# A transformer block with a routed mixture of experts on eight cores: weight conversions, modulation chunks and routing rearranged

## The diff under test

There are 18 conversions and 14 direct experts instead of 24 and 8; DIRECT lists the latter. Expert 1 is loaded behind the gate, the later direct ones in two pieces of 768 KB instead of four of 384 KB, one piece per turn at most. The w_ada chunks 6 and 7 move behind the gate, into two buffers of their own. The gate handles its last 512 tokens in units of 256, so 14 tiles of w_o are inside it instead of 12. Routing runs in chunks of 5, 5, 4 and 2 tiles. The reciprocal root of the second norm moves from ScalarE and VectorE to GpSimd (an addition and a power of -0.5). The overflow lists are fetched at turn 1, and ScalarE no longer waits for them ahead of turn 0.

```diff
-NPC = 24
+NPC = 18
...
-        DIRECT = (0, 13, 16, 18, 21, 23, 26, 29)
+        DIRECT = (0, 1, 11, 13, 15, 16, 18, 20, 21, 23, 25, 26, 28, 30)
         PRE = [s for s in range(NE) if s not in DIRECT]
         assert len(PRE) == NPC
         SEQ = list(range(11)) + list(range(NE, NE + NST)) + list(range(11, NE))
         NS = NE + NST
-        NPIECE_W = 4
+        NPIECE_W = 2
...
-        MSW = [m.rearrange("p (k n) -> p k n", n=512) for m in (mslot, mslot1)]
+        MSL = [mslot, mslot1] * 3 + [rg(20480, 4096), rg(28672, 4096)]
+        MSW = [m.rearrange("p (k n) -> p k n", n=512) for m in MSL]
+        MSB = [6, 7] * 3 + [4, 5]
...
-        M2_CX = {(0, 1): 0, (1, 0): 1, (1, 3): 2, (2, 2): 3, (3, 1): 4}
-        M2_B = {1: 5, 6: 6, 11: 7}
+        M2_CX = {(0, 2): 0, (1, 1): 1, (2, 0): 2, (2, 3): 3, (3, 2): 4}
+        M2_B = {4: 5}
...
-        CHK = ((0, 6), (6, 6), (12, 4))
+        CHK = ((0, 5), (5, 5), (10, 4), (14, 2))
+        NQ = len(CHK)
...
-        WO_BANK = [4] * 12 + [0, 2, 4, 0]
+        cmw = rg(O_LG, 480, F32).rearrange("p (j n) -> p j n", n=32)
+
+        WO_BANK = [4] * 14 + [0, 2]
 
         def chunk_of(t):
-            return min(t // 6, 2)
-
-        WO_AT = {9: 0, 11: 1, 13: 2, 15: 3, 17: 4, 19: 5, 21: 6, 23: 7, 24: 8, 26: 9, 28: 10, 30: 11}
+            return [q for q in range(NQ) if CHK[q][0] <= t][-1]
+
+        GU = [(oc, t0, n) for t0, n in ((0, 512), (512, 512), (1024, 512), (1536, 256), (1792, 256)) for oc in range(8)]
+        NGU = len(GU)
+
+        def units_for(t):
+            return max(i for i, u in enumerate(GU) if u[1] <= t * 128) + 1
+
+        WO_AT = {10: 0, 12: 1, 14: 2, 16: 3, 18: 4, 20: 5, 22: 6, 24: 7, 26: 8, 28: 9, 30: 10, 32: 11, 35: 12, 38: 13}
+        WOF_AT = {0: 0, 1: 1, 3: 2, 4: 3, 6: 4, 7: 5, 8: 6, 9: 7}
         NPIECE = 10
 
         def behind_gate():
             row = None
             sq = None
             router = []
-            piece = NPIECE
-            for i in range(32):
+            q, piece = -1, NPIECE
+            for i in range(NGU):
                 yield "gb", i
-                if i < 8:
-                    yield "wof", i
+                if i in WOF_AT:
+                    yield "wof", WOF_AT[i]
                 if piece < NPIECE:
-                    yield "rt", (0, piece)
+                    yield "rt", (q, piece)
                     piece += 1
                 if router:
                     t = router.pop(0)
                     yield "lg", t
-                    if t == 5:
-                        piece = 0
+                    if t in (4, 9):
+                        q, piece = q + 1, 0
                 if sq is not None:
                     yield "sq", sq
                     sq = None
@@ -308,19 +318,24 @@
                         yield "tr", row
                         router.append(row)
                     row = sq = t
-                if i in (10, 14, 18, 22, 26):
+                if i in (4, 10, 15, 20, 25, 30):
                     yield "pc", i
+            yield "early", 0
+            yield from (("row", 13), ("wo", 14), ("tr", 13), ("sq", 14))
             while piece < NPIECE:
-                yield "rt", (0, piece)
+                yield "rt", (q, piece)
                 piece += 1
-            yield "early", 0
-            yield from (("row", 11), ("wo", 12), ("tr", 11), ("sq", 12), ("wo", 13), ("lg", 11), ("row", 12), ("sq", 13),
-                        ("rt", (1, 0)), ("rt", (1, 1)), ("tr", 12), ("wo", 14), ("row", 13), ("sq", 14),
-                        ("rt", (1, 2)), ("rt", (1, 3)), ("lg", 12), ("tr", 13), ("wo", 15), ("row", 14), ("sq", 15),
-                        ("rt", (1, 4)), ("rt", (1, 5)), ("rt", (1, 6)), ("lg", 13), ("tr", 14), ("row", 15), ("lg", 14),
-                        ("rt", (1, 7)), ("rt", (1, 8)), ("rt", (1, 9)), ("tr", 15), ("lg", 15))
-            for piece in range(NPIECE):
-                yield "rt", (2, piece)
+            yield from (("wo", 15), ("lg", 13), ("row", 14), ("sq", 15), ("rt", (2, 0)), ("rt", (2, 1)), ("tr", 14), ("row", 15), ("rt", (2, 2)),
+                        ("rt", (2, 3)), ("lg", 14), ("tr", 15), ("rt", (2, 4)), ("rt", (2, 5)), ("rt", (2, 6)), ("lg", 15))
+            for p in range(7, NPIECE):
+                yield "rt", (2, p)
+            for p in range(NPIECE):
+                yield "rt", (3, p)
+                if p == 6:
+                    yield "m2", 6
+                    yield "m2", 7
+            yield "m2e", 6
+            yield "m2e", 7
...
-            if SEQ[j] in PRE or SEQ[j] >= NE:
+            if SEQ[j] in PRE:
                 LOADS_AT.setdefault((j - NB) * 28 // (NS - 1 - NB), []).append(j)
+        OV_AT = {2: (11,), 5: (12,)}
+        assert SEQ[11] == NE and SEQ[12] == NE + 1
         PIECES_AT = {}
         for j in range(NB, NS):
             if SEQ[j] not in PRE and SEQ[j] < NE:
                 for i in range(NPIECE_W):
                     s0 = j - NB + 1 + i
-                    while len(PIECES_AT.get(s0, ())) >= 2:
+                    while s0 in PIECES_AT:
                         s0 += 1
                     PIECES_AT.setdefault(s0, []).append((j, i))
...
             def mod2(n):
-                bk = 6 + n % 2
+                bk = MSB[n]
                 e.wait_ge(*ms_ready(n))
                 if n < 2:
                     e.wait_ge(a_kv, 5 + n)
-                elif n == 7:
-                    e.wait_ge(v_pre, 4)
+                elif n < 6:
+                    e.wait_ge(v_m2, n - 1)
                 else:
-                    e.wait_ge(v_m2, n - 1)
+                    e.wait_ge(v_wo, 28)
                 if 2 <= n < 6:
                     for j in range(4):
-                        ins = rows8(ps[bk][:, 2 * j:2 * j + 2], MSW[n % 2], j * 128, 128, lambda k: scb[:, k, :])
+                        ins = rows8(ps[bk][:, 2 * j:2 * j + 2], MSW[n], j * 128, 128, lambda k: scb[:, k, :])
                 else:
                     for k in range(8):
-                        ins = e.matmul(ps[bk][:], lhsT=scb[:, k, 0:1].to_broadcast([128, 128]), rhs=MSW[n % 2][:, k, :], start=k == 0, stop=k == 7)
+                        ins = e.matmul(ps[bk][:], lhsT=scb[:, k, 0:1].to_broadcast([128, 128]), rhs=MSW[n][:, k, :], start=k == 0, stop=k == 7)
                 ins.then_inc(p_md, 1)
...
-                    e.wait_ge(a_wq, 2 * t + 1)
-                    e.activation(out=rstd2[:, t:t + 1], in_=ss2[:, t:t + 1], func=AF.Sqrt, bias=EPS).then_inc(a_wq, 1)
                 elif what == "row":
                     t = arg
-                    e.wait_ge(v_rw, t + 1)
+                    e.wait_ge(g_rw, 2 * t + 2)
...
-            e.wait_ge(v_ov, 1)
...
-                elif what == "sq":
-                    t = arg
-                    e.wait_ge(a_wq, 2 * t + 2)
-                    e.reciprocal(out=rstd2[:, t:t + 1], in_=rstd2[:, t:t + 1]).then_inc(v_rw, 1)
...
+                elif what == "m2e":
+                    mod2(arg)
...
-            e.wait_ge(p_rp, 6)
-            precast(1)
             e.wait_ge(p_rp, 9)
             win_load(2, W_CX1)
+            e.wait_ge(p_rp, 12)
             precast(1)
-            e.wait_ge(p_rp, 13)
-            precast(1)
-            e.wait_ge(p_rp, 16)
+            e.wait_ge(p_rp, 15)
             m2_load(0)
+            e.wait_ge(p_rp, 17)
             precast(1)
             e.wait_ge(p_rp, 20)
             win_load(0, W_B)
             e.wait_ge(v_rp, 20)
             m2_load(1)
-            precast(1)
+            r0 = expert_of(0) * 128
+            e.dma_start(out=wx[0], in_=wmoe_d[r0:r0 + 128, :]).then_inc(d_wx[0], 16)
             e.wait_ge(p_md, md_m2(0))
             m2_load(2)
-            r0 = expert_of(0) * 128
-            e.dma_start(out=wx[0], in_=wmoe_d[r0:r0 + 128, :]).then_inc(d_wx[0], 16)
             e.wait_ge(p_md, md_m2(1))
             m2_load(3)
             precast(1)
@@ -1305,18 +1316,13 @@
             e.dma_start(out=WSr[1], in_=wa_d).then_inc(d_ws[1], 16)
             e.wait_ge(p_md, md_m2(2))
             m2_load(4)
-            precast(1)
+            win_load(3, W_GA0)
             e.wait_ge(p_md, md_m2(3))
             m2_load(5)
-            win_load(3, W_GA0)
-            e.wait_ge(p_md, md_m2(4))
-            m2_load(6)
             precast(1)
             e.wait_ge(p_cx, 32)
             win_load(2, W_GA1)
-            e.wait_ge(p_md, md_m2(5))
-            m2_load(7)
-            e.wait_ge(p_b, 8)
+            e.wait_ge(p_b, 6)
             precast(1)
...
-                if i in (0, 4, 7, 10, 13, 17, 20, 23, 26, 29):
+                if i in (2, 6, 10, 14, 19, 23, 28):
...
+                elif what == "sq":
+                    t = arg
+                    e.wait_ge(a_wq, t + 1)
+                    e.tensor_scalar(out=rstd2[:, t:t + 1], in0=ss2[:, t:t + 1], scalar1=1e-6, scalar2=None, op0=ALU.add).then_inc(g_rw, 1)
+                    e.wait_ge(g_rw, 2 * t + 1)
```

(84 more changed lines are left out.)

18 lines of the change are left out of this document (9 added, 9 removed).

## The program it belongs to

```python
def hierarchical_moe(h, w_group, b_group, w_router, b_router, w_up, w_down):
...
    g_prob = jax.nn.softmax((t @ w_group + b_group).astype(jnp.float32), axis=-1)   # (n, N_GROUPS)
    p_g, g_idx = lax.top_k(g_prob, 1)                                                # (n, 1)
...
    top_p, top_i = lax.top_k(jax.nn.softmax(e_sel, axis=-1), TOP_K)
    gate = p_g * top_p / jnp.sum(top_p, axis=-1, keepdims=True)                      # (n, TOP_K)
...
    for e in range(N_EXPERTS):
        a, u = jnp.split(t @ w_up[e], 2, axis=-1)
        y = y + combine[:, e:e + 1] * ((jax.nn.silu(a) * u) @ w_down[e])
...
        mod = (jax.nn.silu(c) @ w_ada[l] + b_ada[l])[:, None, :]           # (B, 1, 6D)
        sh1, sc1, g1, sh2, sc2, g2 = jnp.split(mod, N_MOD, axis=-1)
...
        h = modulate(rmsnorm(x, norm1_g[l]), sh1, sc1)
        x = x + g1 * token_mixer_latent(h, k_ctx, v_ctx, cos, sin, w_in[l], w_conv[l], b_conv[l],
                                        w_a[l], w_b[l], sink[l], w_o[l])
...
        h = modulate(rmsnorm(x, norm2_g[l]), sh2, sc2)
        x = x + g2 * hierarchical_moe(h, w_group[l], b_group[l], w_router[l], b_router[l], w_up[l], w_down[l])
...
    return rmsnorm(x, final_g)
```

## The kernel as it stood

| what | before |
|---|---|
| time, median of 3 | 1126.91 us (1120.9 to 1128.65) |
| the profiled execution | 1130.25 us, span 1128.6 us (slowest core, 7) |
| spans of the eight cores | 1094.3 to 1128.6 us |
| mean granted clock, by core | 0.849 to 0.864 |
| PE / DVE / ACT / POOL busy | 728.7 / 530.0 / 394.3 / 348.5 us |
| w_cast<-wmoe | 24 issues of 1536.0 KB, 34.2 us to landing |
| s_B<-w_cast | 24 issues of 1536.0 KB, 63.7 us to landing on the SyncE queue |
| s_B<-wmoe direct | 28 pieces of 384.0 KB and one of 1536.0 KB |
| s_B<-wada | 12 issues of 1024.0 KB, 36.3 us to landing |

### Profiler output for the unedited kernel

The page is one execution under the profiler, slowest core; times in us unless marked ns, Lnnn a source line. Parts: engine busy times, 40 slices in busy tenths (PEclk is TensorE's granted clock), DMA queues, the critical chain, the costliest instruction groups (busy, mean ns, idle before and its releaser), DMA issues. The chain is left out here.

```text
span 1128.6 us, 15346 instructions; the slowest of 8 cores (1094.3 to 1128.6 us)
## 1 busy us (share of the span) xinstructions
PE 728.7 (65%) x5004; PEld 416.8 (37%) x5004; DVE 530.0 (47%) x1000; ACT 394.3 (35%) x710; POOL 348.5 (31%) x328
## 2 busy tenths in 40 slices
PE   0368845847399999818999930474667575778600
PEld 0234422313145555303444410353545444556400
DVE  0158622324168888814335434442444334455534
ACT  0356311211056666302777640221222222223243
POOL 4000100000035555300000236453752558556500
PEclk9989977868699999869999975686898879789955
DMA  9979999999979999999999575599998789998679
GB/s 181 230 188 142 128 132 138 139 133 145 133 106 108 107 138 112 141 191 159 169 176 260 181 177 140 149 205 232 213 221 209 149 167 189 206 219 208 97 213 390
DMA packets 79714, 195.27 MB, mean 173 GB/s; under 512 B 15625, under 2 KB 16137, under 8 KB 75792
## 3 DMA queue, kind: packets, MB, share of 16 engines
q0 software_dynamic: 43552, 102.51, 65.0%
q1 hardware_dynamic: 32304, 84.19, 24.0%
q10 hardware_dynamic: 3776, 7.53, 2.6%
HBM read 242.51 MB, written 94.93 MB: 299 GB/s over the span
## 5 line engine op out<-in xcount | busy, mean ns | idle before, releaser
L368 PE MATMUL ps<-s_B 128*128 128x512 bf16 (+1 forms) x904 | 219.1, 394 | 28.7 <-DMA s_B<-win 23.7
L368 PEld LDWEIGHTS ps<-s_B 128*128 128x128 bf16 x904 | 87.0, 101 | 138.4 <-issue 54.8
L1386 POOL DMA_INDIRECT acc_rows<-s_B,s_slst x64 | 102.5, 1602 | 105.8 <-DVE s_B L1218 75.0
L653 PE MATMUL ps<-s_B 128*128 128x256 bf16 x1088 | 129.0, 278 | 7.2 <-ACT s_B L851 3.9
L851 ACT ACTIVATE s_B<-ps,s_B,s_A 128x256 bf16<-128x256 bf16 x136 | 65.7, 563 | 161.6 <-PE ps L639 147.6
L779 ACT ACTIVATE s_B<-ps 128x512 bf16<-128x512 f32 (+1 forms) x184 | 84.5, 536 | 103.6 <-PE ps L509 103.6
L653 PEld LDWEIGHTS ps<-s_B 128*128 128x128 bf16 x1088 | 107.7, 100 | 34.0 <-issue 17.4
L639 PE MATMUL ps<-s_identb,s_B 128*128 128x128 bf16 x544 | 46.9, 255 | 111.0 <-DMA s_B<-h_rows,s_slst 103.1
L1198 DVE TENSOR_SCALAR s_B<-ps,s_A,s_B 128x256 bf16<-128x256 bf16 x136 | 46.4, 403 | 107.0 <-PE ps L639 85.4
L1359 POOL DMA_INDIRECT slot_list<-s_pay,s_posi x32 | 31.5, 983 | 202.3 <-DVE s_posi L1114 194.2
L1329 POOL TENSOR_TENSOR s_B<-s_B,s_m 128x512 bf16<-128x512 bf16 x60 | 67.9, 1150 | 69.2 <-ACT s_B L779 69.0
(11 more groups left out here) (179 smaller groups left out, 1007.0 us busy)
## 6 DMA issues: line engine op xcount, KB each, us to landing
w_cast<-wmoe POOLq DMA_DIRECT2D x24, 1536.0 KB, 34.2
s_B<-w_cast SPq DMA_DIRECT2D x21, 1536.0 KB, 63.7
s_B<-x SPq DMA_DIRECT2D x27, 512.0 KB, 23.7
s_B<-wada POOLq DMA_DIRECT2D x12, 1024.0 KB, 36.3
s_B<-wmoe POOLq DMA_DIRECT2D x28, 384.0 KB
s_B<-win POOLq DMA_DIRECT2D x8, 1024.0 KB, 41.8
acc_rows<-s_B SPq DMA_DIRECT2D x16, 512.0 KB, 15.8
s_B<-acc_rows SPq DMA_DIRECT2D x16, 512.0 KB, 12.1
```

Source lines behind the costliest of these rows:

```text
L368: ins = e.matmul(out, lhsT=w[:, k, c0:c0 + n], rhs=x(k), start=k == 0, stop=k == 7)
L653: ins = e.matmul(ps[UB[q]][:, j * 256:(j + 1) * 256], lhsT=wup_v(b)[:, k, c0:c0 + 128], rhs=xgT[s % 2][:, k, :], start=k == 0, stop=k == 7)
L1386: e.indirect_dma_start(out=acc_d, out_offset=bass.IndirectOffsetOnAxis(ap=idx_col(SEQ[p], h)[0], axis=0), in_=yb[p % NY][h], in_offset=Non ...
```

## Timing with the edit

Change in run time: -3.5%.

The changed kernel takes 1086.52 us (median), the kernel before 1130.3 us beside it; the ratio is 0.9654 with a 95% interval of 0.9605 to 0.9704, so 3.5% faster. The medians are over all executions, the ratio only over those that no part of the chip slowed. A repeat in another session gave 0.9656 (0.9572 to 0.974). One execution was profiled: 1089.74 us, span 1088.1 us on its slowest core, 7.

What follows compares the result with a forecast made beforehand. The prediction took the kernel before the attention to be bound by its DMA engines. Its terms, -40 front, -3 attention, -8 chain, -5 overflow step, +2 gate units, +8 experts, sum to -46 us: about 1081 us, range 1048 to 1115.

Steps and rivals of the forecast that it cites:

- the discount: Front, before the attention: of 59 us of transfer leaving, only 40 us is taken as returning.
- fewer conversions there: Attention: three conversions fewer save about 3 us.
- a shorter chain: Between gate and experts: two projections moved into the gate, a two-tile last routing chunk and no ScalarE square root save 8 us.
- the overflow step: Between gate and experts: it no longer holds ScalarE (7.8 us); perhaps 5 us count, since the gather ends close by.
- the smaller units: Gate: handling tokens in units of 256 costs about 2 us.
- a quiet stretch: Between gate and experts: the late chunks and expert 1, 3.7 MB or 27 us of queue, fall inside it.
- The 0.45 of DMA share: Between gate and experts: DMA share read from the profile, with TensorE busy for 3.91 us of 40.
- the 23.7 us wait for w_in: TensorE's wait for a w_in load, counted in the 99 us of load waits between 60 and 560 us.
- five more direct experts: Expert stage: five more converting loads on the gathers' queue, in pieces twice as large, add 8 us to gather waits.
- The strongest other side: Gathers lose 70 us behind larger pieces, the front returns only 35: 1152 us; slower by over 1% had chance 0.09.

## Review

### Why the prediction was right, and where its steps were not

**The main cause.** The kernel became 3.5% faster because fewer weight conversions run while its front is limited by the DMA engines. With four unused conversions added to the changed kernel ahead of the attention, and nothing else, the front became 44.4 us longer and the ratio to the kernel before was 0.997 (0.9946 to 0.9993) instead of 0.9654 (0.9627 on the same chip, there with smaller pieces in the expert stage). With all 24 conversions back the ratio was 0.9974 (0.9936 to 1.0011): the rest of the change together gives nothing that was measured. The forecast, 1081 us (1048 to 1115) with 0.82 for faster, named this cause, and 1086.5 us was measured. That the two are so close is in part luck: between the median points of the cores the front came out 27 us better than forecast, and everything behind it 39 us worse.

**Front: -40 us forecast, -67 us measured.** The forecast priced what left the front, four of nine conversions and two w_ada chunks, at 59 us by their bytes, and this was sized well: 11 us for a conversion was forecast and 11.1 measured (44.4 / 4), and 7.5 us for a w_ada chunk against 9.7 (two put back cost 19.4 us). The step that failed is the discount: "not all of it returns, because the chunks stay double-buffered and VectorE's chain comes next". All of it returned, 44.4 + 19.4 = 64 of the 67 us. At a DMA share of 1.01 with TensorE busy for 61 us in 100 there was no second limit close by, and TensorE's granted clock rose from 0.79 to 0.88 with it. The next limit shows only at the end of the changed front, where TensorE is busy for 23.97 of the last 24 us. What the remaining 3 us are was not tried.

**Attention: -3 us forecast for fewer conversions there, 0 measured.** It takes 149.4 us before and after, although its DMA share went from 1.00 to 0.66. A full DMA queue was no limit there, since TensorE was busy for 148.85 of 150 us.

**Gate and routing: -11 us forecast, +8.7 measured.** The forecast took 8 us off for a shorter chain and 5 for the overflow step, and added 2 for the smaller units. The step that failed is a term put at nothing: 3.7 MB (two w_ada chunks and expert 1) were to fit into a quiet stretch. The 0.45 of DMA share behind this was that of the stretch's last 40 us; over the whole of it the share was 0.65, and it became 0.88. With the two chunks taken back to the front, the stretch from the last gate to the first expert turn took 235.1 us, 10 us below the 245.3 before (traced in another session), close to the -11 us of the forecast; with them behind the gate it took 250.3 beside it. The first gather then came 5.7 us behind the last list scatter instead of 17.0. The queues show how: the 3.7 MB themselves are through before the last scatter, but they hold up the writes of the residual rows, and with these SyncE's first loads of converted experts. Those loads then fill the engines (a share of 77% for their queue on core 7) while the last lists land and are reloaded; with the chunks in front they had ended. That the chunks make the delay is shown by the run; this way of it is read from the queues and was not tried by itself. Two smaller terms were left out: TensorE works 13 us more in the last gate (134.8 to 147.8 us busy; two more w_o tiles, eight more units), of which the tail behind it gets 6 back (23.2 to 17.3 us), and the root on GpSimd waits behind ten list scatters. Moving the root back took the wait from 21.1 to 3.9 us, brought 35 us of table loads and three conversions issued early with it, and gave no time. The forecast also counted the 23.7 us wait for w_in as front; it stands at the start of the last gate, and a wait of 15.4 us for VectorE, which waits for the w_o weights, took its place.

**Experts: +8 us forecast, +24 measured.** The mis-sized term is that of five more direct experts: it was priced as a little more waiting in the gathers' queue, and the DMA time of the converting loads was left out. Cutting the pieces in half changed nothing (354.5 us against 352.1 and 356.9 for whole pieces), while the old number of direct experts brought the stage back to 331.5 us. So it is five direct experts at about 5 us each. The queue shares show where: a converting load of 1.57 MB took 52 / 5 = 10.5 us of all sixteen engines, a plain load of the converted copy 27 / 5 = 5.5 us (10.8 and 4.5 us between the kernels with small pieces and with 24 conversions), and the stage's DMA share was 0.90 before and 0.92 after. TensorE's waits for gathers in the stage rose from 78.7 to 94.6 us (median of the cores). That the DMA engines' time, and not the order of the queue, is what the gathers wait for fits these sums, but no run took the two apart. The Trainium skill, "DMA: Bandwidth & Descriptors", section "Issuing engines are not separate DMA queues", says that the transfers of all issuing engines end up on the same 16 DMA engines and interleave; the trace agrees, as the two queues together fill 90% of them.

**The strongest other side did not come.** It had the gathers lose 70 us behind larger pieces, for 1152 us. With the pieces cut in half the expert stage did not become shorter by anything that could be told.

### What to carry to other kernels

Price a transfer by the stage in which it runs: where the DMA engines were full and TensorE idle, transfers priced at 59 us by their bytes came back as 64 us, and in the attention, as full but bound by TensorE, nothing came back. By the time of its packets a conversion through memory cost 13.7 us of the engines here, and 5.5 more for the plain load behind it, a direct converting load 10.5 us. So by these numbers a conversion pays only in a stage that has room for it; the attention has, at a share of 0.66, but conversions moved there were not tried. Before a quiet stretch is filled, look at the share of the whole stretch, and at which transfers of other queues will slide, and onto what.

### What the runs showed of the hardware

- A converting load costs about twice the DMA time of a plain load of the same written size: 10.5 against 5.5 us for 1.57 MB, over sixteen engines (10.8 against 4.5 in a second pair of kernels). A conversion from memory to memory took 13.7 us by its packets and made the front 11.1 us longer.
- An indirect scatter of 128 list entries holds GpSimd for 0.97 to 1.12 us and starts every 1.25 us, so ten of them delay its other work by 12 us; the power function beside them takes 0.57 us for one element per partition.
- Small transfers on one queue come late when another queue fills the engines. With plain expert loads at 77% (core 7), ScalarE's reload, which waits for the last list scatter to land, was issued 10.4 us after that scatter and the first gather 8.0 us after the reload (medians of the cores). Without them it was 2.2 and 3.1 us in the kernel before, and 2.3 and 3.4 with the two chunks back in front.
